# Prompt's even stages: twelve more convolution taps on TensorE, the output projection's gated half first, the next norm's rows behind the layer norm

### What does this kernel compute?

```
def even_mixer(h, ...):
    z = h @ w_in                                   # q, k, v, glr, r, glu
    o, s_new = gla_scan(q, k, v, log_a, gla_s)     # 4 heads, chunks of tokens
    oa = rmsnorm(o, gla_norm) * silu(r)            # 512 wide, the "gated" half
    u = ga * sigmoid(gg)
    c, buf_new = causal_dwconv(u, conv_buf, conv_w, conv_b)   # 31 taps, 512 channels
    c = silu(layernorm(c, ln_g, ln_b))             # 512 wide
    y = concatenate([oa, c]) @ w_out               # 1024 x 1024
x = x + rmsnorm(y)                                 # post norm
h = rmsnorm(x)                                     # pre norm of the next stage
```

### What was edited?

All of it concerns the prompt's blocks; the sample's stage keeps its order.

- The taps j = 19 to 30 of chunk 2 go from VectorE to TensorE: three behind the gated norm's sum of each head, into a bank held for them. VectorE adds the bank to its own part of chunk 2 behind the last head.
- The first half of the output projection begins with its 16 products of the gated part, into four banks, ahead of the layer norm's sums; the 16 products of the convolution's part are added later, where the half stood.
- The layer norm takes its chunks in the order 3, 2, 0, 1. The squares of the next pre norm stand between its copies (k = 0 to 3 ahead of chunk 0, k = 4 to 7 behind the mean), their sum behind the layer norm's sums, the root ahead of the Silu, and the eight products on VectorE behind the layer norm's last.

`pe_ahead` and `act_ahead` are split for this: `pe_ahead_io` and `act_ahead_io` keep the input of the next x, `pe_ahead_sum` the sum of squares. The rest of the diff:

```diff
...
@@ -1209,14 +1226,41 @@
 
-def pe_out(N, pe, place, sig, names, cat, nk, waits, early=()):
+def pe_out_first(N, pe, place, name, cat, ks, waits):
+
+    T, i = tokens(place), WNUM[place, name]
+    w, banks = wview(N, i), []
+    pe_wait_w(N, pe, i)
+    for oc in range(4):
+        ps, freed = N.claim(("y",) + place + (oc,))
+        pe_wait_bank(pe, N, freed)
+        banks.append(ps)
+        for k in ks:
+            pe.wait_ge(*waits(k))
+            pe.e.matmul(ps[:, 0:T], lhsT=w[:, k, oc * 128:(oc + 1) * 128], rhs=cat(k), start=(k == 0), stop=False)
+    return banks
+
+
+def pe_out(N, pe, place, sig, names, cat, nk, waits, early=(), banks=None):
 
     T = tokens(place)
+    begun = banks
     for half in range(2):
         i = WNUM[place, names[half]]
         w = wview(N, i)
         pe_wait_w(N, pe, i)
         ahead = early if half == 0 else ()
+        if begun and half == 0:
+            for oc in range(4):
+                for k in range(4, nk):
+                    pe.wait_ge(*waits(k))
+                    mm = pe.e.matmul(begun[oc][:, 0:T], lhsT=w[:, k, oc * 128:(oc + 1) * 128], rhs=cat(k), start=False, stop=(k == nk - 1))
+                key = ("y",) + place + (oc,)
+                mm.then_inc(*N[sig].up(key))
+                if oc >= 2:
+                    pe_sum_y(N, pe, place, oc - 2)
+            N.wfree[i] = (sig, key)
+            continue
         order = sum(ahead, ()) + tuple(k for k in range(nk) if k not in sum(ahead, ()))
@@ -1466,22 +1510,43 @@
         mm.then_inc(*up("flat"))
+    if isP:
+        held = N.hold(1)
+        N.tap_bank, freed = N.claim(("taps2", g), held[0])
+        pe_wait_bank(pe, N, freed)
     for h in range(4):
         key = ("gn", kind, g, h)
         ps, freed = N.claim(key)
         pe_wait_bank(pe, N, freed)
         pe.wait_ge(N["act_even"], ("sqo", kind, g, h))
         pe.e.matmul(ps[:, 0:T], lhsT=N.ones_bf[:], rhs=B.sqo[:], start=True, stop=True).then_inc(*up(key))
-    pe_ahead(N, pe, place)
+        if isP:
+            pe_taps(N, pe, g, range(31 + 3 * h, 34 + 3 * h))
+    if isP:
+        N.release(held)
+    cat = lambda k: B.sr[:, k, :] if k < 4 else B.ccb[:, k - 4, :]
+    cat_mark = lambda k: (N["dve_even"], ("cat", kind, g, k)) if k < 4 else (N["act_even"], ("cat", kind, g, k))
+    pe_ahead_io(N, pe, place)
+    banks = None
+    if isP:
+        banks = pe_out_first(N, pe, place, "EO0", cat, range(4), cat_mark)
+    else:
+        pe_ahead_sum(N, pe, place)
     for n, buf in (("ln1", B.ccb), ("ln2", B.ccs)):
         ps, freed = N.claim((n, kind, g))
         pe_wait_bank(pe, N, freed)
-        for c in range(4):
+        for i, c in enumerate(LN_ORDER[kind]):
             pe.wait_ge(N["act_even"], (n, kind, g, c))
-            mm = pe.e.matmul(ps[:, 0:T], lhsT=N.ones_bf[:], rhs=buf[:, c, :], start=(c == 0), stop=(c == 3))
+            mm = pe.e.matmul(ps[:, 0:T], lhsT=N.ones_bf[:], rhs=buf[:, c, :], start=(i == 0), stop=(i == 3))
         mm.then_inc(*up((n, kind, g)))
-    pe_out(N, pe, place, "pe_even", ("EO0", "EO1"), lambda k: B.sr[:, k, :] if k < 4 else B.ccb[:, k - 4, :], 8,
-           lambda k: (N["dve_even"], ("cat", kind, g, k)) if k < 4 else (N["act_even"], ("cat", kind, g, k)))
+    if isP:
+        pe_ahead_sum(N, pe, place)
+    pe_out(N, pe, place, "pe_even", ("EO0", "EO1"), cat, 8, cat_mark, banks=banks)
+
+
+PE_TAPS = [(3, j) for j in range(31)] + [(2, j) for j in range(19, 31)]
+DVE_TAPS = {"P": [(c, j) for j in range(31) for c in range(3) if (c, j) not in PE_TAPS], "S": [(c, j) for j in range(31) for c in range(4)]}
+LN_ORDER = {"P": (3, 2, 0, 1), "S": (0, 1, 2, 3)}
 
@@ -1489,10 +1554,11 @@
     pe.wait_ge(N["act_even"], ("ub", g))
-    for j in js:
-        pe.wait_ge(N["act_even"], ("diag", g, j))
-        pe.e.matmul(N.tap_bank[:, 0:512], lhsT=B.diag[j % 3][:], rhs=B.ub[:, 3, j:j + 512], start=(j == 0), stop=(j == 30),
-                    skip_group_check=True).then_inc(*N["pe_even"].up(("ptap", g, j)))
+    for n in js:
+        c, j = PE_TAPS[n]
+        pe.wait_ge(N["act_even"], ("diag", g, n))
+        pe.e.matmul(N.tap_bank[:, 0:512], lhsT=B.diag[n % 3][:], rhs=B.ub[:, c, j:j + 512], start=(n in (0, 31)), stop=(j == 30),
+                    skip_group_check=True).then_inc(*N["pe_even"].up(("ptap", g, n)))
 
@@ -1507,10 +1573,11 @@
     B = N.ev["P"]
-    for j in js:
-        if j >= 3:
-            act.wait_ge(N["pe_even"], ("ptap", g, j - 3))
-        act.e.activation(out=B.diag[j % 3][:], in_=N.ident[:], func=AF.Copy, scale=N.cbp[:, 3, j:j + 1]).then_inc(*N["act_even"].up(("diag", g, j)))
+    for n in js:
+        c, j = PE_TAPS[n]
+        if n >= 3:
+            act.wait_ge(N["pe_even"], ("ptap", g, n - 3))
+        act.e.activation(out=B.diag[n % 3][:], in_=N.ident[:], func=AF.Copy, scale=N.cbp[:, c, j:j + 1]).then_inc(*N["act_even"].up(("diag", g, n)))
 
@@ -1618,27 +1685,36 @@
         act.e.activation(out=B.sqo[:], in_=B.oT[:, h, :], func=AF.Square).then_inc(*up(("sqo", kind, g, h)))
+        if isP:
+            act_diag(N, act, g, range(31 + 3 * h, 34 + 3 * h))
         act.wait_ge(N["pe_even"], key)
         if h:
             act.wait_ge(N["dve_even"], ("on", kind, g, h - 1))
         act.e.activation(out=B.rs[:], in_=N.bank(key)[:, 0:T], func=AF.Ln, bias=N.eps_t[:], scale=1.0 / 128.0).then_inc(*N.frees(key, "act_even", key))
         act.wait_ge(N["act_even"], key)
         act.e.activation(out=B.rs[:], in_=B.rs[:], func=AF.Exp, scale=-0.5).then_inc(*up(("rs", kind, g, h)))
-    act_ahead(N, act, place)
-    act_ahead_root(N, act, place)
+    act_ahead_io(N, act, place)
     if not isP:
+        act_squares(N, act, place, range(8))
+        act_ahead_root(N, act, place)
         act.wait_ge(N["st_sconv"], 15)
-    for c in range(4):
+    for c in LN_ORDER[kind]:
+        if isP and c == 0:
+            act_squares(N, act, place, range(4))
         act.wait_ge(N["act_even" if isP and c == 3 else "dve_even"], ("cc", kind, g, c))
         act.e.copy(out=B.ccb[:, c, :], in_=B.cc[:, c, :]).then_inc(*up(("ln1", kind, g, c)))
         act.e.activation(out=B.ccs[:, c, :], in_=B.cc[:, c, :], func=AF.Square).then_inc(*up(("ln2", kind, g, c)))
     key = ("ln1", kind, g)
     act.wait_ge(N["pe_even"], key)
     act.e.activation(out=B.mean[:], in_=N.bank(key)[:, 0:T], func=AF.Copy, scale=1.0 / 512.0).then_inc(*N.frees(key, "act_even", ("mean", kind, g)))
+    if isP:
+        act_squares(N, act, place, range(4, 8))
     act.wait_ge(N["dve_even"], ("var", kind, g))
     act.e.activation(out=B.var[:], in_=B.var[:], func=AF.Ln, bias=N.eps_t[:], scale=1.0).then_inc(*up(("sd", kind, g)))
     act.wait_ge(N["act_even"], ("sd", kind, g))
     act.e.activation(out=B.var[:], in_=B.var[:], func=AF.Exp, scale=-0.5).then_inc(*up(("rv", kind, g)))
+    if isP:
+        act_ahead_root(N, act, place)
     for c in range(4):
@@ -1660,8 +1736,8 @@
         nc = 3 if kind == "P" else 4
-        while self.n < min(upto * nc // 4, 31 * nc):
-            j, c = self.n // nc, self.n % nc
+        while self.n < min(upto * nc // 4, len(DVE_TAPS[kind])):
+            c, j = DVE_TAPS[kind][self.n]
             self.n += 1
@@ -1767,17 +1843,23 @@
                     *N.frees(("S", h, blk), "dve_even", ("Ss", h, blk)))
-    taps.emit(dve, 104)
+    taps.emit(dve, 99 if isP else 104)
     for h in range(4):
         dve.wait_ge(N["act_even"], ("rs", kind, g, h))
         dve.e.scalar_tensor_tensor(out=B.tmp[:], in0=B.oT[:, h, :], scalar=N.gn[:, 0, :], in1=B.rs[:], op0=ALU.mult, op1=ALU.mult).then_inc(*up(("on", kind, g, h)))
-        taps.emit(dve, 108 + 4 * h)
+        taps.emit(dve, 102 + 3 * h if isP else 108 + 4 * h)
         dve.wait_ge(own, ("on", kind, g, h))
         dve.wait_ge(N["act_even"], ("sr", kind, g, h))
         dve.e.tensor_tensor(out=B.sr[:, h, :], in0=B.tmp[:], in1=B.sr[:, h, :], op=ALU.mult).then_inc(*up(("cat", kind, g, h)))
         dve.wait_ge(own, ("cat", kind, g, h))
-    taps.emit(dve, 124)
-    dve_ahead(N, dve, place)
+    if isP:
+        dve.wait_ge(own, ("tap", kind, g, 18, 2))
+        dve.wait_ge(N["pe_even"], ("ptap", g, len(PE_TAPS) - 1))
+        dve.e.tensor_tensor(out=B.cc[:, 2, :], in0=B.cc[:, 2, :], in1=N.bank(("taps2", g))[:], op=ALU.add).then_inc(
+            *N.frees(("taps2", g), "dve_even", ("cc", kind, g, 2)))
+    else:
+        taps.emit(dve, 124)
+        dve_ahead(N, dve, place)
     dve.wait_ge(N["act_even"], ("mean", kind, g))
```

More of the change, by code:

```diff
@@ L1060, in pe_ahead, with pe_ahead_io @@
         pe_rows(N, pe, True)
-    elif place[2] == "even":
+    else:
+        pe_ahead_io(N, pe, place)
+    pe_ahead_sum(N, pe, place)
+def pe_ahead_io(N, pe, place):
+    nxt = stage_after(place)
+    if place[2] == "even":
         yt, xt = end_tiles(place)
@@ L1066, in pe_ahead, with pe_ahead_sum @@
             pe_xin(N, pe, *nxt[0:2], xt)
+def pe_ahead_sum(N, pe, place):
+    nxt = stage_after(place) if place else STAGES[0]
+    T = tokens(nxt)
     key = ("ssq", "pre") + nxt
```

(9 more changed lines are left out.)

### Where does the old version spend its time?

How to read it: one execution, slowest core, us unless ns; L and a number is a source line. 1 busy time by engine, 2 the same in 40 slices (tenths; PEclk the granted TensorE clock), 3 DMA queues, 4 the chain that set the end, 5 groups by cost and what they waited for, 6 DMA issues and landing times.

```text
span 2645.5 us, 41881 instructions; the slowest of 8 cores (2626.7 to 2645.5 us)
## 1 busy us (share of the span) xinstructions
PE 2058.2 (78%) x12831; PEld 1097.4 (41%) x12969; DVE 1625.5 (61%) x2813; ACT 1355.0 (51%) x2709; POOL 534.3 (20%) x933
## 2 busy tenths in 40 slices
PE   6858649999688998895845289996878457799985
PEld 3323224444453444342313044445536246644454
DVE  3856938493447867475873876858455144295954
ACT  2454548474355757445544176756543222385843
POOL 3410102130001322010000022313001056431421
PEclk9868879999789999997977589998988655599997
DMA  8999983999932556483464256666587999766866
GB/s 248 212 137 173 122 137 127 197 204 176 143 120 98 182 170 227 147 204 81 128 137 140 67 173 210 214 205 240 153 191 156 215 303 331 249 213 209 239 205 208
DMA packets 136709, 482.15 MB, mean 182 GB/s; under 512 B 16051, under 2 KB 70621, under 8 KB 103059
## 3 DMA queue, kind: packets, MB, share of 16 engines
q1 hardware_dynamic: 77723, 322.12, 39.0%
q0 software_dynamic: 55744, 151.83, 30.5%
q10 hardware_dynamic: 3024, 5.51, 0.7%
HBM read 493.93 MB, written 156.33 MB: 246 GB/s over the span
## 4 chain that ended last, share of the span: by engine, by line
PE 48%; DVE 18%; DMA 12%; issue 11%; ACT 5%; SPq 4%; DVEq 1%; POOL 0%; ACTq 0%; POOLq 0%; another core or an unknown queue 0%
PE ps L1208 18%; PE ps L1886 11%; DMA wslot<-wsc 4%; DVE ffn_P_c0t L2036 4%; PE ps L1243 3%; PE ps L1494 2%; DVE ffn_P_act L2045 2%; DVE yT_P L1163 2%; DMA tile<-xp 2%; PE ps L1072 1%; DVE hT L1127 1%; PE ps L2247 1%; DMA y_p<-tile 1%; PE ps L2412 1%; PE ps L1389 1%
## 5 line engine op out<-in xcount | busy, mean ns | idle before, releaser
L1208 PE MATMUL ps<-hT,wslot 128*128 128x512 bf16 (+1 forms) x4680 | 911.7, 354 | 134.8 <-DMA wslot<-wsc 69.9
L1208 PEld LDWEIGHTS ps<-hT,wslot 128*128 128x128 bf16 x4760 | 438.7, 101 | 595.7 <-issue 162.2
L1997 ACT ACTIVATE ffn_P_c0t<-ps,ffnp 128x512 f32<-128x512 f32 x352 | 277.4, 788 | 78.6 <-DVE ffn_P_act L2045 78.5
L1886 PE MATMUL ps<-ffn_P_act,wslot 128*128 128x512 bf16 x1378 | 315.9, 383 | 2.2 <-issue 0.5
L2039 DVE SCALAR_TENSOR_TENSOR ffn_P_c0t<-ffn_P_up,ffnp,ffn_P_c0t 128x512 f32<-128x512 f32 x352 | 264.4, 751 | 37.3 <-DVE ffn_P_c0t L2036 0.9
L2036 DVE SCALAR_TENSOR_TENSOR ffn_P_c0t<-ffn_P_up,ffnp,ffn_P_c0t 128x512 f32<-128x512 f32 x352 | 262.3, 745 | 27.7 <-ACT ffn_P_c0t L1997 27.3
L1163 DVE TENSOR_TENSOR yT_P<-yT_P,rstd_post 128x512 f32<-128x512 f32 x128 | 86.4, 686 | 297.9 <-ACT rstd_post L1113 297.9
L1673 DVE SCALAR_TENSOR_TENSOR ev_P_cc<-ev_P_ub,cbp,ev_P_cc 128x512 f32<-128x512 f32 x360 | 252.7, 760 | 0.6
L1994 ACT COPY ffn_P_up<-ps 128x512 f32<-128x512 f32 x352 | 206.8, 587 | 40.1 <-PE ps L1208 39.7
L1886 PEld LDWEIGHTS ps<-ffn_P_act,wslot 128*128 128x128 bf16 x1408 | 138.6, 99 | 169.5 <-issue 8.7
L471 POOL DMA_DIRECT2D s_kv<-c x176 | 85.8, 488 | 515.1 <-PE ps L1448 221.6
(11 more groups left out here) (342 smaller groups left out, 2882.6 us busy)
## 6 DMA issues: line engine op xcount, KB each, us to landing
wslot<-wsc SPq DMA_DIRECT2D x198, 1024.0 KB, 7.4
s_kv<-c POOLq DMA_DIRECT2D x128, 510.0 KB, 9.5
od_S_cst<-c SPq DMA_DIRECT2D x48, 1024.0 KB, 7.9
wsc<-w_up POOLq DMA_DIRECT2D x20, 1024.0 KB, 67.0
s_kv<-c POOLq DMA_DIRECT2D x32, 504.0 KB, 9.0
wslot<-wsc SPq DMA_DIRECT2D x20, 768.0 KB, 8.4
wslot<-wsc SPq DMA_DIRECT2D x25, 512.0 KB, 5.6
wstage<-w_in_even SPq DMA_DIRECT2D x10, 1024.0 KB, 14.8
```

The source lines that it names most:

```text
L1208: mm = pe.e.matmul(ps[0:M, 0:T], lhsT=w[:, k, col0:col0 + M], rhs=N.hT[:, k, 0:T], start=(k == 0), stop=(k == 7))
L1886: mm = pe.e.matmul(N.down[o][:, 0:T], lhsT=w[:, j - k0, oc * 128:(oc + 1) * 128], rhs=B.act[:, j, :], start=(j == 0), stop=(j == 21))
L1997: act.e.activation(out=cd, in_=psv, func=AF.Identity, bias=N.ffnp[:, ch, prow + 3:prow + 4], scale=N.ffnp[:, ch, prow + 2:prow + 3]).then_inc(
```

### How fast was the old version?

| what | us |
|---|---|
| measured time, median of 3 runs | 2668.02 (2666.66 to 2787.32) |
| profiled execution, its own time | 2647.02 |
| span of its slowest core | 2645.5 (cores 2626.7 to 2645.5) |
| TensorE busy | 2058.2 (78%) |
| VectorE busy | 1625.5 (61%) |
| ScalarE busy | 1355.0 (51%) |
| taps on VectorE (L1673, prompt) | 252.7, 360 of 760 ns |
| taps on TensorE (L1494) | 131.7, 248 of 654 ns |

### Did it help?

About level: a run takes 0.38% less time than it did.

| | before | after |
|---|---|---|
| measured, median | 2662.02 us (14 runs, 2658.5 at the lowest) | 2654.74 us (14 runs, 2643.13 at the lowest) |
| ratio of the times | | 0.9962, 95% interval 0.9947 to 0.9978 |
| profiled: span of the slowest core | 2645.5 us | 2654.7 us |
| profiled: mean of the eight cores' spans | 2637.7 us | 2635.3 us |
| taps on VectorE | 360, 252.7 us | 312, 221.9 us |

What follows compares the result with a forecast made beforehand. The prediction took the tail behind the last head as the bound, ended by the next x, VectorE's taps or something behind the stage. 3 + 0 + 6 + 2 = 11 us off 2668 us gave 2657 us, range 2645 to 2669.

Steps and rivals of the forecast that it cites:

- 3 us kept of the first prompt block: First prompt block: tail has the third block's form, saving 6 us, of which the wait behind the second may eat half.
- 0 of the second: Second prompt block: gain worth nothing, as TensorE behind it waits for a weight load landing at 396.0 us.
- 6 of the third: Third prompt block: tail waits for x until 1212.2 us; 3 us net plus 3.5 us, together 6 us; moved taps buy nothing.
- 2 of the fourth: Fourth prompt block: VectorE's taps end the tail; 2 us saved, gated products included.
- 3 us for the rows: Third block, behind x: next norm's 5.0 us on VectorE leave the path, 2 us come back, 3 us net.
- 3.5 us for sixteen products done ahead: Third block, output projection's first half: sixteen gated products done while the chain waits elsewhere, 0.22 us each, 3.5 us.
- the 2 us allowed for them: Third block: four squares and the root ahead of the Silu, and layer norm copies partly behind x, cost 2 us.
- 12 taps off VectorE (8.3 us): Fourth block's tail: 12 fewer taps on VectorE, three in 2.07 us, are 8.3 us.
- 12 to 23 us of taps on TensorE: Fourth block: TensorE makes 12 taps, two in 1.98 or 3.78 us, so 12 to 23 us beside about 15 us of heads.
- copies that lose their cover: Fourth block: copies of chunks 0 and 1 no longer hide under taps; no separate size given.
- half of the first block's 6 us: Wait for weights behind the second block: may eat half of the first block's 6 us, since DMA is full there.
- The strongest way to be slower: Low-clock taps, 23 us behind each block's heads, lengthen the fourth tail 8 us, collide with others' products: 2675 us.

### Why was the prediction right in the sum and wrong in two terms?

The forecast was 11 us off 2668 us, so 2657 us, out of four terms: 3 us kept of the first prompt block, 0 of the second, 6 of the third, 2 of the fourth. Measured was a ratio of 0.9962 (0.9947 to 0.9978), 10 us. That the sum came out within 1 us was luck: the fourth term was 6.5 us too small, the first 3 us too large, and some 5 us of what the two late tails saved does not show in the device time.

**The main cause.** Two tails got shorter, for two different reasons (a tail is the stretch from the last head of attention to the last output product, here the median of the eight cores). In the third block the tail waits for the next x; behind it the next norm's rows (5.0 us on VectorE) stood in the way of the layer norm, and the gated half of the output projection behind it. The new order alone took 5.7 us off that tail (59.9 to 54.2 us), the moved taps alone 0.4 us. In the fourth block the x is early and VectorE's taps set the pace; the moved taps alone took 6.1 us off (52.9 to 46.8 us), the order alone 2.3 us. With both, the tails shrank by 6.5 and 8.5 us. With the change in these two blocks alone the kernel took 0.9970 (0.9949 to 0.9991) of its time before.

**The third block: right, with its parts off.** The forecast was 3 us for the rows and 3.5 us for sixteen products done ahead, 6 us together; 6.5 us came. The Silu started 17.8 us behind the x instead of 22.3 on the slowest cores, 4.5 us rather than 3 (5.1 us in the median of the cores, from the last piece of x on): ScalarE's copies and squares that were put back on the path cost less than the 2 us allowed for them. From the Silu to the last output product it saved 2.2 us, not 3.5 (median 17.7 to 15.6 us). The forecast took all sixteen gated products (those of the output projection's first half with the gated part) off that stretch, but the four of the first bank stood ahead of the Silu already in the kernel before:

```profile
1229.07 1.20 PE L1243 MATMUL ps<-ev_P_sr,wslot 128*128 128x512 bf16 x4
```

So twelve products left it, 2.6 us at 0.22 us each. The first products behind the Silu run at the low clock in both kernels, and how many differs from core to core (5 to 11 before, 3 to 12 after). On the slowest core of after, twelve took 5.84 us, the granted clock was 0.52 from 1231.0 to 1236.6 us and 1.00 in the 9 us behind it:

```profile
1230.92 5.84 PE L1257 MATMUL ps<-ev_P_ccb,wslot 128*128 128x512 bf16 x12 [3.78 <-ACT ev_P_ccb L1720]
```

One part came out larger than forecast and the other smaller, and most of the two errors cancelled.

**The fourth block: the term mis-sized, 2 us against 8.5.** The forecast weighed 12 taps off VectorE (8.3 us) against 12 to 23 us of taps on TensorE and against copies that lose their cover. Two things were missed. First, TensorE had the room: beside the heads it had been busy 3.23 us of 15, and the new taps ran in 2.81 us for three, within the 2.9 us that a head takes ScalarE anyway. Second, VectorE's taps were not only a sum to be paid at the end; they stood ahead of and between the heads, and ScalarE waited 1.3 to 2.2 us for VectorE at each of the last three. With four taps fewer ahead of the first head, one fewer in two of the turns and none left in the last, the heads took 4.4 us less (22.0 to 17.6 us from the end of attention to the last gated product on VectorE). The copies' loss of cover was real but small: from VectorE's end to the start of the mean it was 3.3 us and became 4.2 us. Up to the Silu the balance is 5.1 us, and with the taps moved and nothing else it was the same 5.1 us. The output projection behind the Silu gave another 3.4 us (18.4 to 15.0 us): 2.6 us for the twelve products that left it, the rest because fewer of its products ran at the low clock (median 5 after, 8 or 9 before).

**The first block: wrong, nothing of it was kept.** Its tail did get 6.3 us shorter and the second one's 7.1 us, and the stage behind them was reached 14 us earlier. But with the change in these two blocks alone the kernel took 1.0012 (0.9994 to 1.0030) of its time before. The failed step is that half of the first block's 6 us would survive the wait for weights behind the second block. That wait ended at a median of 392.8 us before and 394.7 us after, whatever TensorE had saved. With these two blocks changed alone, the table loads in front of the weights began 6.8 us earlier, and the last of them was through the queue at 375.2 us, no earlier than the 374.4 us of before. The trace of before could have warned: 26 to 32 us of idle TensorE stand there, and the table loads in front of the weights take some 117 us with the DMA engines 0.8 to 0.9 busy. Why they ended no earlier was not tried.

**The strongest way to be slower did not come.** It was taps at the low clock, 23 us behind the heads. The granted clock in two stretches of block 3 (the first from the end of attention on; columns are busy us and counts of each engine, then the granted clock); first before, then after:

```profile
1355.00:1370.00 15.00, 3.23 (x12) 1.18 (x11) 14.76 (x24) 9.28 (x16) 0.96 (x2) 0.75 0.78 223
1370.00:1382.00 12.00, 4.00 (x12) 1.25 (x12) 11.39 (x22) 7.08 (x19) 0.00 (x0) 0.50 0.01 1
```

```profile
1345.00:1360.00 15.00, 12.17 (x34) 5.13 (x35) 13.27 (x22) 13.53 (x30) 0.96 (x2) 1.00 0.90 156
1360.00:1372.00 12.00, 8.08 (x36) 3.25 (x34) 6.54 (x11) 8.50 (x21) 0.00 (x0) 1.00 0.25 79
```

The first stretch with the taps moved and nothing else, then with the order changed and nothing else:

```profile
1373.80:1388.80 15.00, 12.18 (x33) 5.16 (x33) 13.27 (x21) 13.77 (x30) 0.96 (x2) 1.00 0.83 222
```

```profile
1355.00:1370.00 15.00, 3.12 (x11) 1.16 (x11) 14.75 (x23) 9.22 (x16) 0.96 (x2) 0.64 0.69 191
```

The attention in front leaves TensorE at 2.4 GHz (two taps in 1.98 us), and the taps themselves keep it there: 12.17 us busy of 15 and a clock of 1.00, where 3.23 us busy went with 0.75 and then 0.50, which is 1.2 GHz. The Trainium skill, "TensorE: Matmul & The Clock Gate", section "What's actually happening", says that the default state is throttled and that activity releases the throttle; by that rule, the trace agrees. What profits are the gated products behind the heads. Thirteen of them took 5.71 us with the order alone and 2.97 us with the whole change:

```profile
1377.17 5.71 PE L1240 MATMUL ps<-ev_P_sr,wslot 128*128 128x512 bf16 x13 [2.93 <-DVE ev_P_sr L1873]
```

```profile
1363.09 2.97 PE L1240 MATMUL ps<-ev_P_sr,wslot 128*128 128x512 bf16 x13 [1.01 <-DVE ev_P_sr L1853]
```

The layer norm's four sums of squares also got faster, 1.91 us before and 1.02 us after, but not by the taps. In this block they took 1.91 us on all eight cores with the taps moved alone, and 1.03 us on all eight with the order alone, in which the sixteen gated products stand right in front of them. Before, after, the taps alone, the order alone:

```profile
1382.77 1.91 PE L1481 MATMUL ps<-ev_P_ccs,ones_bf 128*128 128x512 bf16 x4
```

```profile
1367.75 1.02 PE L1540 MATMUL ps<-ev_P_ccs,ones_bf 128*128 128x512 bf16 x4
```

```profile
1395.93 1.91 PE L1541 MATMUL ps<-ev_P_ccs,ones_bf 128*128 128x512 bf16 x4
```

```profile
1383.77 1.03 PE L1541 MATMUL ps<-ev_P_ccs,ones_bf 128*128 128x512 bf16 x4
```

**What stays open.** The tails of the third and fourth blocks together are 15.0 us shorter, and the interval of the measured gain ends at 14.1 us. The difference was not lost between the two tails: from the border behind the third block's stage to the end of the fourth block's attention it took 91.6 us before and 91.7 us after (medians over the cores). In the two profiled executions the third block's tail began 4.2 us later after the change (1185.9 to 1190.1 us, with the cores 11 to 16 us apart), and the fourth block's tail ended 11.4 us earlier (1399.2 to 1387.8 us). Whether the later start is scatter or a price of the change in front of it was not tried.

### What carries over to other kernels?

Ask of every stage alike what ends its tail, since one edit can work by different parts in different stages: here the order counted where an input came late, and the moved taps where VectorE set the pace. A saving in front of a wait is worth nothing if the wait ends when it did before, as here behind a queue of loads; look for the next idle stretch of the main engine downstream, and for what ends it, before counting the saving. When work is taken from an engine that alternates with others in a loop, count what the others waited for it in each turn, and not only the busy time that leaves it. When products are moved ahead of a wait, count those that stood there already.

### What did the runs show of the hardware that was not expected?

Moving fp32 taps of 0.94 us each into a nearly idle stretch of TensorE did not slow the bf16 products behind them but sped them up: the granted clock of the stretch went to 1.00, where it was 0.64 with the order alone, and thirteen gated products behind it took 2.97 us in place of 5.71 us. The effect did not reach far: with the taps alone the granted clock of the next 12 us was 0.71 and the layer norm's sums of squares took 1.91 us, as before. And one execution's slowest core (2654.7 us after, 2645.5 us before) pointed the wrong way about a change whose ratio over 14 runs of each kernel is 0.9962.
